# The current frame's tap of a causal convolution, computed on ScalarE instead of VectorE

### Which function is being tuned?

```python
def _conv_ffn(h, w_up, conv_w, conv_b, w_down):      # w_up 1024 x 5632, w_down 2816 x 1024
    S = h.shape[1]
    z = h @ w_up
    zp = jnp.pad(z, ((0, 0), (CONV_W - 1, 0), (0, 0)))
    zc = conv_b + sum(zp[:, t:t + S, :] * conv_w[t] for t in range(CONV_W))
    gate, val = zc[..., :D_FF], zc[..., D_FF:]
    return (jax.nn.silu(gate) * val) @ w_down
```

### What does the change do?

ScalarE makes `conv = z * w2 + b` for the current frame, for the gate ahead of silu and for the value behind it; VectorE starts with the second tap once ScalarE has it. ScalarE's wait for the odd unit, with its copy of weights, now stands between silu and the value's tap.

```diff
--- before.py
+++ after.py
@@ -244,8 +244,8 @@
     for c in range(KD):
         names += ([f"f{c + 1}"] if c + 1 < KD else []) + [f"lo{c}"]
     norm_dve = Steps(sem("norm_dve"), names)
-    up_act = Steps(sem("up_act"), ["silu"])
-    up_dve = Steps(sem("up_dve"), [f"{n}{j}" for j in range(2) for n in ("in", "keep", "c", "d", "e")]
+    up_act = Steps(sem("up_act"), ["c0", "silu", "c1"])
+    up_dve = Steps(sem("up_dve"), [f"{n}{j}" for j in range(2) for n in ("in", "keep", "d", "e")]
                    + ["g", "g_hi", "g_lo"], 1)
     fin_pe, fin_act = Steps(sem("fin_pe"), ["ssq", "spread"]), Steps(sem("fin_act"), ["rms"])
     fin_dve = Steps(sem("fin_dve"), ["inv", "diag"] + [f"o{c}" for c in range(KD)], 1)
@@ -492,14 +492,21 @@
                            scale=1.0 / D).then_inc(*ffn_act.did("rms"))
             act.wait_ge(*ffn_pe.at("spread", t))
             act.activation(rms_inv[:, :], bank[5][:, :], ACT.Copy).then_inc(*ffn_act.did("inv"))
-            unit_behind(t, U_UP + 1)
-            act.wait_ge(*up_dve.at("e0", t * KF))
-            act.activation(silu[:, :], conv[0][:, :], ACT.Silu).then_inc(*up_act.did("silu"))
-            for f in range(1, KF):
-                for j in range(2):
-                    unit_behind(t, U_UP + j, f * 2)
+
+            def last_tap(f, j):
+
+                act.wait_ge(evac[j], t * B_TILE + f + (B_UP + 1))
+                act.activation(conv[j][:, :], z[j][:, 2:TT + 2], ACT.Identity, bias=par_col(C_CB + f + j * KF),
+                               scale=par_col(C_CW + 4 * KF + f + j * KF)).then_inc(*up_act.did(f"c{j}"))
+
+            for f in range(KF):
+                if f:
+                    unit_behind(t, U_UP, f * 2)
+                last_tap(f, 0)
                 act.wait_ge(*up_dve.at("e0", t * KF + f))
                 act.activation(silu[:, :], conv[0][:, :], ACT.Silu).then_inc(*up_act.did("silu"))
+                unit_behind(t, U_UP + 1, f * 2)
+                last_tap(f, 1)
 
             for p in range(KD // 2):
                 for j in range(2):
@@ -776,10 +783,12 @@
                     dve.wait_ge(evac[j], t * B_TILE + f + (B_UP + 1))
                     dve.tensor_scalar(halo[:, col + 2 * KF, :], z[j][:, TT:TT + 2], 1.0, None,
                                       ALU.mult).then_inc(*up_dve.did(f"keep{j}"))
-                    dve.tensor_scalar(conv[j][:, :], z[j][:, 2:TT + 2], par_dyn(C_CW + 4 * KF, ch), par_dyn(C_CB, ch),
-                                      ALU.mult, ALU.add).then_inc(*up_dve.did(f"c{j}"))
-                    for tap, name, before in ((1, "d", "c"), (0, "e", "d")):
-                        then(f"{before}{j}")
+                    for tap, name in ((1, "d"), (0, "e")):
+                        if tap:
+                            dve.wait_ge(*up_act.at(f"c{j}", it))
+                            then(f"in{j}")
+                        else:
+                            then(f"d{j}")
                         dve.scalar_tensor_tensor(out=conv[j][:, :], in0=z[j][:, tap:TT + tap],
                                                  scalar=par_dyn(C_CW + 2 * KF * tap, ch), in1=conv[j][:, :],
                                                  op0=ALU.mult, op1=ALU.add).then_inc(*up_dve.did(f"{name}{j}"))
```

### What does the profiler show before the change?

The page is one execution under the profiler, slowest core; times in us unless marked ns, Lnnn a source line. Parts: engine busy times, 40 slices in busy tenths (PEclk is TensorE's granted clock), DMA queues, the critical chain, the costliest instruction groups (busy, mean ns, idle before and its releaser), DMA issues.

```text
span 2978.5 us, 33138 instructions
## 1 busy us (share of the span) xinstructions
PE 2904.0 (97%) x13472; PEld 2405.9 (81%) x13472; DVE 1627.9 (55%) x3090; ACT 515.6 (17%) x707; POOL 302.7 (10%) x131
## 2 busy tenths in 40 slices
PE   7999899999999999999999999999999999999998
PEld 6888777777788888888888888888888888888886
DVE  2786379994436525676125553566432563466621
ACT  3332232222212201000112210100011221110000
POOL 3323344444300000000000000000000000000000
PEclk9999999999999999999999999999999999999999
DMA  7656877778763365555655346555656344655554
GB/s 260 214 191 233 282 256 273 255 266 302 252 210 142 128 218 192 197 192 197 232 200 186 138 156 226 184 198 190 232 201 224 142 143 176 218 184 198 189 206 170
DMA packets 104120, 614.58 MB, mean 206 GB/s; under 512 B 11552, under 2 KB 11808, under 8 KB 40352
## 3 DMA queue, kind: packets, MB, share of 16 engines
q1 hardware_dynamic: 103968, 612.46, 58.6%
HBM read 474.00 MB, written 138.41 MB: 206 GB/s over the span
## 4 chain that ended last, share of the span: by engine, by line
PE 87%; DVE 5%; DMA 4%; POOL 1%; ACT 1%; issue 1%; SPq 0%; POOLq 0%; DVEq 0%; ACTq 0%
PE bank L825 25%; PE bank L826 25%; PE bank L830 24%; DMA w_split<-w_both 4%; PE bank L886 3%; PE bank L873 2%; PE bank L874 2%; PE bank L875 2%; POOL w_both L370 1%; ACT w_both L384 1%; DVE kp L651 1%; DVE z L774 1%; PE bank L955 1%; PE bank L947 0%; PE bank L945 0%
## 5 line engine op out<-in xcount | busy, mean ns | idle before, releaser
L825 PE MATMUL bank<-h_hi,w_both 128*128 128x512 f32 x2400 | 949.3, 396 | 15.1 <-DVE z L774 14.6
L826 PE MATMUL bank<-h_lo,w_both 128*128 128x512 f32 x2400 | 935.7, 390 | 0.0
L830 PE MATMUL bank<-h_hi,w_both 128*128 128x512 f32 x2400 | 593.4, 389 | 0.0
L825 PEld LDWEIGHTS bank<-h_hi,w_both 128*128 128x128 f32 x2400 | 451.3, 188 | 120.7 <-DVE z L774 22.8
L826 PEld LDWEIGHTS bank<-h_lo,w_both 128*128 128x128 f32 x2400 | 451.4, 188 | 96.8 <-issue 4.8
L830 PEld LDWEIGHTS bank<-h_hi,w_both 128*128 128x128 f32 x2400 | 450.5, 188 | 93.6
L370 POOL TENSOR_TENSOR w_both<-raw,w_both 128x1024 fp32r<-128x1024 f32 x124 | 301.6, 2432 | 483.1 <-ACT w_both L384 483.0
L783 DVE SCALAR_TENSOR_TENSOR conv<-z,params,conv 128x512 f32<-128x512 f32 x352 | 307.4, 873 | 12.4
L825 PE MATMUL bank<-g_hi,w_both 128*128 128x512 f32 x704 | 277.6, 394 | 3.9 <-ACT w_both L384 2.4
L826 PE MATMUL bank<-g_lo,w_both 128*128 128x512 f32 x704 | 275.0, 391 | 0.0
L774 DVE TENSOR_TENSOR z<-bank,rms_inv 128x512 f32<-128x512 f32 x176 | 121.6, 691 | 201.0 <-PE bank L830 189.8
(11 more groups left out here) (187 smaller groups left out, 3033.4 us busy)
## 6 DMA issues: line engine op xcount, KB each, us to landing
w_both<-w_split SPq DMA_DIRECT2D x372, 1024.0 KB, 4.8
w_split<-w_both SPq DMA_DIRECT2D x124, 1024.0 KB, 7.4
raw<-w_units SPq DMA_DIRECT2D x124, 512.0 KB, 5.3
x_in<-x_t SPq DMA_DIRECT2D x32, 256.0 KB, 5.4
res<-x_t SPq DMA_DIRECT2D x32, 256.0 KB, 5.1
out<-res SPq DMA_DIRECT2D x32, 256.0 KB, 6.9
masks<-masks_in SPq DMA_DIRECT2D x1, 1152.0 KB, 10.3
gm_w<-gm_wt SPq DMA_DIRECT2D x1, 256.0 KB, 6.9
```

Source lines behind the costliest of these rows:

```text
L825: pe.matmul(dst, w_hi[slot][:, off + k, :], rhs_hi(k), start=first and k == 0, stop=False)
L826: pe.matmul(dst, w_hi[slot][:, off + k, :], rhs_lo(k), start=False, stop=False)
L830: mm = pe.matmul(dst, w_lo[slot][:, off + k, :], rhs_hi(k), start=False, stop=last and k == n - 1)
```

### What were the times without the change?

| | before |
|---|---|
| median of 3 runs (lowest to highest) | 2983.37 us (2977.39 to 2983.59) |
| profiled execution, its time / its span | 2980.26 us / 2978.5 us |
| TensorE matmuls busy | 2904.0 us (97%) |
| VectorE busy | 1627.9 us (55%) |
| ScalarE busy | 515.6 us (17%) |
| GpSimd busy | 302.7 us (10%) |
| granted TensorE clock, share of full speed | 0.992 |
| ScalarE's copy of a unit's high part, L384, x122 | 1060 ns each |
| ScalarE's silu, L502, x84 | 632 ns each |
| VectorE's two accumulated taps, L783, x352 | 873 ns each |
| VectorE's first tap with bias, L779 | 541 ns each |

### Faster or slower?

Run time went up by 0.58%.

In runs of both kernels side by side the kernel after took 2995.11 us (median of 7, 2990.3 to 3002.24) and the kernel before 2981.28 us (median of 7): ratio 1.0058, 95% interval 1.0044 to 1.0071. By the ratio the change makes the kernel slower by 17 us (0.0058 x 2981.28), with an interval of 13 to 21 us; the two medians by themselves differ by 13.8 us, which lies inside it. The profiled execution has a span of 2993.3 us, 14.8 more than before.

A forecast was written before the change was run, and what follows sets the result against it. VectorE, held up by GpSimd, was taken to bound the first tile, TensorE the later tiles. About 20 pairs at 1.1 us gave 22 us, plus 1 to 2 at the down projection: 2983 + 23 = 3006 us, range 2980 to 3018.

The forecast's parts named there:

- VectorE bound the first tile through GpSimd's pieces: First tile's convolution: GpSimd's 2.44 us low-half making, twice a pair, holds VectorE; 7.9 us own work plus two 2.05 us blocks.
- nothing change in the later tiles: Later tiles: TensorE sets 10.88 us a pair; ScalarE's 0.63 us tap replaces VectorE's 0.17 and 0.54, costing nothing.
- the copy in front of the value's tap: First-tile pair: 1.06 us weights copy behind silu ends at 4.7 us after z0, so the value's tap ends at 5.35.
- the gate's hand-over: First-tile pair: the gate's first taps, with one tap on ScalarE, end 2.95 us after z0.
- the term of the blocks: First-tile pair: GpSimd's blocks cost 2.9 and 2.4 us; with 7.9 own work, 13.1 to 13.2 us, 1.1 more than before.
- 22 us were forecast for the pairs: First tile's feed-forward convolution: 1.1 us more a pair, on the path in about 20 pairs.
- the passage to the down projection: End of the first tile's convolution stage: 1 to 2 us more, because g_lo comes later.
- The way to a faster kernel: First tile: GpSimd's blocks hidden in VectorE's waits and PSUM reads; 0.6 us saved in 20 pairs, 2971 us; faster: chance 0.14.

### Why was the prediction right, and what it mis-sized?

The forecast was 3006 us, 23 us slower, in a range of 2980 to 3018; 2995.11 us was measured, 17 us slower by the ratio 1.0058 (1.0044 to 1.0071).

The main cause: in the first tile the convolution's VectorE work sets the pace, because GpSimd's making of the weights' low halves (a piece of 2.4 us, twice a pair) holds it up by 4.1 us a pair. The change makes VectorE wait there for ScalarE, and for the value's tap ScalarE first copies a unit of weights (1.04 us). A pair of units went from 11.97 to 12.74 us, TensorE's wait for VectorE's `z` from 14.6 to 30.4 us, and the stage of 22 pairs from 268.25 to 285.63 us: 17.4 us, the whole difference. With GpSimd's pieces for the up projection cut to an eighth the kernels before and after took 2957.65 and 2957.92 us, with the stage at 245.57 and 245.58 us: without its blocks no cost of the change is left that these runs can tell from zero.

- The forecast had VectorE bound the first tile through GpSimd's pieces, and TensorE the later tiles. That held: cutting the pieces to an eighth brought the first tile's pair to 10.88 us, the later tiles' value. In the trace two taps of 1.54 us of work took 3.56 us beside a piece of 2.44 us. The Trainium skill's page "SBUF — State Buffer", section "Who interferes with whom", says that a VectorE instruction with two SBUF inputs contends with a GpSimd instruction that reads SBUF, and that the port pair they share is an exclusive lock. The trace agrees, but for some 0.2 us of the blocked work that runs beside the piece.
- The forecast had nothing change in the later tiles. That held for the time: from the first tile's down projection to the end both executions took 2293.8 and 2293.6 us. One step towards it did not hold: the tap on ScalarE was taken at silu's 0.63 us and took 0.82, and VectorE's next taps started 0.26 us later, not at the same moment; the 0.54 us for which VectorE had waited for TensorE there hid it.
- The forecast had the copy in front of the value's tap delay it, with the remaining taps ready 5.35 us after the gate's `z`; they started at 5.47. With the tap put ahead of the copy the pair was 12.36 us and the kernel 1.0021 (1.0003 to 1.0040) of before. With the copy moved in the same way and all taps left on VectorE, the ratio was 1.0012 (0.9997 to 1.0026) and the pair 11.93 us. So the copy's new place alone costs nothing that can be told from zero; the two hand-overs to ScalarE alone cost about half of the pair's 0.77 us, 0.39; the tap behind the copy adds the other half. The forecast gave the gate's hand-over almost nothing.
- The step that was mis-sized is the term of the blocks. Counted from the gate's `z`, the sum had VectorE held until 7.2 us and later for a full 2.4 us more, which made 13.1 to 13.2 us a pair and was taken as 1.1 over before. Measured were 12.74 us and 0.77 over. From the taps' start at 5.35 us the forecast had 1.85 us of the first piece and 2.4 of the second, 4.25 in all; the taps took 5.15 us for 1.54 of work, so GpSimd added 3.61. The second piece started at 511.03, 0.47 us after the first had ended, and the taps ended 0.55 us after the second (513.97 against 513.42). These two stretches hold 1.02 of the 1.54 us, so by subtraction the other 0.5 us of the taps ran beside the pieces, and the forecast had none there; the rest of these 0.64 us is that the taps met 0.1 us less of the first piece. Against them stand about 0.2 for the gate's hand-over (first taps done at 2.95 in the forecast, 3.12 measured). In all the forecast's pair was 0.4 us too long, of which its rounding to 1.1 had already taken back a little.
- Over the stage, 22 us were forecast for the pairs and 16.6 measured between the first pair and the last; 1 to 2 us were forecast for the passage to the down projection and 0.8 measured. That makes 17.4 where the forecast had 23.
- The way to a faster kernel, priced at 2971 us, had GpSimd's pieces fall into VectorE's waits for ScalarE and its reads of `z` from PSUM, so that the blocks are hidden. It did not come in the steady pairs: of 4.8 us of pieces only 0.66 fell into a wait (the first piece began at 508.16, the taps at 508.82). It exists, though: with the value's tap ahead of the copy the last pairs of the stage did this, one of them in 10.94 us.

### What carries over to other kernels?

Work that is moved off a busy engine but stays in its chain of waits is not saved: here VectorE's busy time fell by 91 us and it waited 148 us for the engine that took the work over. Only the first tile paid for that: there a pair gave up two taps of 0.54 us and got 2.23 us of waits. Before such a move, look at what the receiving engine does in order ahead of it in each stage, and price the moment at which the result is there, not the busy time. Where two engines exclude each other (here VectorE and GpSimd), read the loss from the stage in which both work; the average over the kernel (VectorE 55% busy) hides that it was busy for 163.2 of 170 us, 96%, in the middle of that stage, and that part of this was blocked time, which the profile counts as busy: 3.56 us for two taps that take 1.54 alone.

### What did the runs show of the hardware?

- ScalarE's operation with scale and bias from SBUF, one value per partition, took 0.80 to 0.82 us for 128x512, and silu with constants 0.63 us. The Trainium skill's page "ScalarE: Activation LUTs", section "What ACT_TABLE_LOAD costs", gives 186 ns + 0.833 ns per column and 93 ns for each such operand. That makes an estimate of 799 ns for two operands and 612 for none, and the trace agrees with both within some 20 ns (means of 814 and 632).
- An operation of VectorE that GpSimd blocks does part of its work beside the piece: the gating product took 2.77 us, from 508.24 to 511.01 in the kernel before, beside a piece that ended at 510.46, so it ended 0.55 us after the piece although it takes 0.69 us alone.
- What gets blocked is not only what reads two tensors from SBUF: the split of the gating product, which reads one, took 2.50 us instead of 0.43 beside a piece, and a copy of two columns 1.55 us instead of 0.16. The reading of a bank to `z` was never longer than 0.69 us in 176 instances, also where a piece ran beside it.
- The first tile can leave the blocked rhythm: with the value's tap ahead of the copy, 16 distances between pairs were 12.3 to 12.4 us and the next five 10.3 to 11.8; with only the copy moved, six in the middle were 9.9 to 14.1 around a steady 11.93. What tips it was not tried.
